# A decoder layer's attention: the copy of a head's values moves from VectorE to ScalarE, and the exponentials move behind a copy of probabilities

## What was changed

VectorE's `values(u)` is split. ScalarE's new `o_copy(u)` takes the copy out of bank 5, with the scale by the reciprocal for "m" and "x" heads, and signals that the bank is free. VectorE's `head_squares(u)` waits for that copy and squares the copied values; for "x" heads VectorE has nothing left to do here. The exponentials get an event of their own. They stood at the place of the scores, two units ahead; now they stand just behind the copy of the transposed probabilities of the unit two before. TensorE's order and VectorE's order stay as they were.

```diff
             two_ahead = max(at - 2, timed[u - 2][0]) if u >= 2 else at - 2
-            EVENTS += [(two_ahead, "scores", unit), (at - 0.1, "probabilities", unit),
+            exps_at = max(two_ahead, timed[u - 2][0] + 0.45) if u >= 2 else two_ahead
+            EVENTS += [(two_ahead, "scores", unit), (exps_at, "exps", unit), (at - 0.1, "probabilities", unit),
                        (at + 0.4, "transpose", unit), (at + 1.1, "values", unit)]
...
+            def o_copy(u):
+                kind, t, h = UNITS[u]
+                o = banks[5][:, 0:P]
+                act.wait_ge(o_done, u + 1)
+                if kind == "x":
+                    dst = OC[:, h, :]
+                    if t and h == 0:
+                        act.wait_ge(aux_done, JOB[("mix2T", t - 1)] + 1)
+                else:
+                    g = h + (4 if kind == "m" else 0)
+                    dst = O[t % 2][:, g, :]
+                    if t >= 2 and g == 0:
+                        act.wait_ge(aux_done, JOB[("mixT", t - 2, 1)] + 1)
+                if kind == "d":
+                    copy(dst, o, o_copied)
+                else:
+                    act.wait_ge(mixed_p, u + 1)
+                    copy(dst, o, o_copied, MS[:, 3, STEP0[u] % 16:STEP0[u] % 16 + 1])
...
-                if what == "scores":
+                if what == "exps":
                     exps(UNIT[arg])
+                elif what == "values":
+                    o_copy(UNIT[arg])
                 elif what == "transpose":
                     pt_copy(UNIT[arg])
...
-            def values(u):
+            def head_squares(u):
                 kind, t, h = UNITS[u]
-                o = banks[5][:, 0:P]
-                dve.wait_ge(o_done, u + 1)
...
-                if kind == "d":
-                    step(dve.tensor_copy(dst, o))
-                else:
-                    dve.wait_ge(mixed_p, u + 1)
-                    step(dve.tensor_scalar(dst, o, r, None, ALU.mult))
                 n, cols = power(("mix", t))
-                dve.tensor_tensor_reduce(out=SQ, in0=dst, in1=dst, scale=1.0 / P, scalar=RMS_EPS,
-                                         op0=ALU.mult, op1=ALU.add, accum_out=cols[:, g:g + 1]).then_inc(o_copied, 1)
                 dve.wait_ge(o_copied, u + 1)
+                step(dve.tensor_tensor_reduce(out=SQ, in0=v, in1=v, scale=1.0 / P, scalar=RMS_EPS,
+                                              op0=ALU.mult, op1=ALU.add, accum_out=cols[:, g:g + 1]))
```

More of the change, by code:

```diff
@@ L433, in build @@
         EVENTS.sort(key=lambda e: e[0])
-        for what in ("scores", "transpose", "values"):
+        for what in ("scores", "exps", "transpose", "values"):
             assert UNITS == [e[2] for e in EVENTS if e[1] == what]
@@ L1341, in probabilities @@
                                          PB[(s0 + 1) % 4][:, 0:n], ALU.mult, ALU.add).then_inc(mixed_p, 1)
-            def values(u):
+            def head_squares(u):
                 kind, t, h = UNITS[u]
-                o = banks[5][:, 0:P]
-                s0 = STEP0[u]
-                r = MS[:, 3, s0 % 16:s0 % 16 + 1]
-                dve.wait_ge(o_done, u + 1)
-                if kind == "x":
-                    dve.wait_ge(mixed_p, u + 1)
[L1351 to L1354, removed]
-                g = h + (4 if kind == "m" else 0)
-                dst = O[t % 2][:, g, :]
-                if t >= 2 and g == 0:
-                    dve.wait_ge(aux_done, JOB[("mixT", t - 2, 1)] + 1)
-                if kind == "d":
-                    step(dve.tensor_copy(dst, o))
-                else:
-                    dve.wait_ge(mixed_p, u + 1)
-                    step(dve.tensor_scalar(dst, o, r, None, ALU.mult))
+                g = h + (4 if kind == "m" else 0)
+                v = O[t % 2][:, g, :]
                 n, cols = power(("mix", t))
-                dve.tensor_tensor_reduce(out=SQ, in0=dst, in1=dst, scale=1.0 / P, scalar=RMS_EPS,
-                                         op0=ALU.mult, op1=ALU.add, accum_out=cols[:, g:g + 1]).then_inc(o_copied, 1)
                 dve.wait_ge(o_copied, u + 1)
+                step(dve.tensor_tensor_reduce(out=SQ, in0=v, in1=v, scale=1.0 / P, scalar=RMS_EPS,
+                                              op0=ALU.mult, op1=ALU.add, accum_out=cols[:, g:g + 1]))
                 if g == 7:
@@ L1435, in _ @@
                     probabilities(UNIT[arg])
-                elif what == "values":
-                    values(UNIT[arg])
+                elif what == "values" and arg[0] != "x":
+                    head_squares(UNIT[arg])
                 elif what == "norm_heads":
```

## The program it belongs to

```python
a1 = causal_attention(d_q[:, :, :, 0], d_k[:, :, :, 0], d_v, scale_d)
a2 = causal_attention(d_q[:, :, :, 1], d_k[:, :, :, 1], d_v, scale_d)
diff_out = rms_norm(a1 - lam * a2, diff_subln_g) * (1.0 - lam_init)
mla_out = rms_norm(causal_attention(q_m, k_m, v_m, ...), mla_out_norm_g)
mixed = jnp.concatenate([diff_out, mla_out], axis=-1)          # per token: 8 heads x 128
h = layer_norm(ALPHA * x + mixed @ w_o, ln1_g, ln1_b)
h = layer_norm(ALPHA * h + memory_attention(h, mem, ...), ln2_g, ln2_b)
h = layer_norm(ALPHA * h + moe_ffn(h, ...), ln3_g, ln3_b)
```

## The kernel as it stood

| what | before |
|---|---|
| median of 3 runs | 1089.27 us (1086.96 to 1089.74) |
| span of the profiled execution | 1086.2 us |
| TensorE busy, whole span | 1018.3 us (94%) |
| VectorE, ScalarE busy, whole span | 427.1 us, 187.5 us |
| TensorE busy, 140 to 420 us | 257.0 of 280 us |
| VectorE, ScalarE busy, 140 to 420 us | 133.1 us, 87.4 us |
| granted TensorE clock, 100 to 140 us, 180 to 220 us, 260 to 300 us | 1.00, 0.89, 0.96 |

### Profiler output for the unedited kernel

The page is one execution under the profiler, slowest core; times in us unless marked ns, Lnnn a source line. Parts: engine busy times, 40 slices in busy tenths (PEclk is TensorE's granted clock), DMA queues, the critical chain, the costliest instruction groups (busy, mean ns, idle before and its releaser), DMA issues.

```text
span 1086.2 us, 13247 instructions
## 1 busy us (share of the span) xinstructions
PE 1018.3 (94%) x4703; PEld 624.5 (57%) x4703; DVE 427.1 (39%) x978; ACT 187.5 (17%) x442; POOL 330.5 (30%) x387
## 2 busy tenths in 40 slices
PE   8999998999897989999999999999999999998586
PEld 3444754475646565455766676656666566664342
DVE  0234545456444436864534342322323223232057
ACT  0010133234323221011111111111111112111003
POOL 2001000020205151073444444443444344542014
PEclk9999999999999999999999999999999999999799
DMA  9900035100005406279999999999999999999886
GB/s 365 299 0 1 1 141 214 43 2 1 1 1 202 167 20 271 82 269 411 409 414 411 412 411 413 410 411 408 410 399 411 394 406 357 409 414 407 308 313 251
DMA packets 61500, 289.66 MB, mean 267 GB/s; under 512 B 14760, under 2 KB 16864, under 8 KB 37120
## 3 DMA queue, kind: packets, MB, share of 16 engines
q1 hardware_dynamic: 41920, 251.94, 58.1%
q0 software_dynamic: 16992, 35.71, 8.6%
q10 hardware_dynamic: 2528, 1.23, 0.5%
HBM read 276.74 MB, written 29.88 MB: 282 GB/s over the span
## 4 chain that ended last, share of the span: by engine, by line
PE 81%; DMA 8%; DVE 6%; issue 2%; POOL 1%; ACT 1%; SPq 0%; DVEq 0%; ACTq 0%; POOLq 0%
PE bank L2124 28%; PE bank L1763 19%; PE bank L2090 14%; PE bank L1944 5%; PE bank L1768 4%; DMA expert_slots<-in_exp_w_gate 3%; DMA expert_slots<-in_exp_w_up 3%; PE bank L1789 3%; PE bank L2019 3%; DMA expert_slots<-in_exp_w_down 3%; PE bank L1884 2%; DVE residual L1695 1%; PE bank L1935 1%; POOL residual L967 1%; PE bank L1868 1%
## 5 line engine op out<-in xcount | busy, mean ns | idle before, releaser
L2124 PE MATMUL bank<-expert_slots,proj 128*64 128x256 f32 (+1 forms) x1664 | 277.3, 383 | 8.1 <-DMA expert_slots<-in_exp_w_gate 7.0
L2124 PEld LDWEIGHTS bank<-expert_slots,proj 128*64 128x64 f32 (+1 forms) x1664 | 208.9, 162 | 78.2 <-issue 32.6
L903 POOL DMA_INDIRECT proj<-h_rows,mem_k_v x160 | 161.1, 1007 | 49.6 <-issue 41.8
L2090 PE MATMUL bank<-expert_slots,proj 128*64 128x512 f32 (+1 forms) x416 | 144.7, 628 | 15.5 <-DMA expert_slots<-in_exp_w_down 8.5
L803 POOL TENSOR_TENSOR rsqrt_io<-rsqrt_io,minus_half 128x1 f32<-128x1 f32 (+2 forms) x20 | 17.2, 859 | 358.1 <-DVE rsqrt_io L1390 150.2
L1455 DVE TENSOR_TENSOR proj<-proj,bank 128x256 f32<-128x256 f32 x53 | 22.3, 421 | 238.0 <-ACT proj L1090 237.9
L1763 PE MATMUL bank<-expert_slots,act_transposed 128*128 128x512 f32 (+2 forms) x280 | 115.9, 571 | 0.0
L2090 PEld LDWEIGHTS bank<-expert_slots,proj 128*64 128x64 f32 (+1 forms) x416 | 53.2, 168 | 85.1 <-issue 84.1
L1658 DVE STREAM_TRANSPOSE proj<-proj 128x1024 f32<-128x1024 f32 x48 | 97.7, 2035 | 2.0 <-DMA proj<-h_rows,mem_k_v 0.7
L996 ACT ACTIVATE proj<-bank 128x256 f32<-128x256 f32 (+4 forms) x111 | 45.6, 413 | 296.8 <-PE bank L1768 225.0
L1665 DVE COPY weights<-bank 128x512 f32<-128x512 f32 x49 | 33.9, 692 | 158.7 <-PE bank L2090 158.7
(11 more groups left out here) (292 smaller groups left out, 1100.8 us busy)
## 6 DMA issues: line engine op xcount, KB each, us to landing
expert_slots<-in_exp_w_gate SPq DMA_DIRECT2D x48, 1024.0 KB, 29.2
expert_slots<-in_exp_w_up SPq DMA_DIRECT2D x48, 1024.0 KB, 29.8
expert_slots<-in_exp_w_down SPq DMA_DIRECT2D x48, 1024.0 KB, 30.0
weights<-in_exp_w_down SPq DMA_DIRECT2D x16, 1024.0 KB
expert_slots<-y_rows SPq DMA_DIRECT2D x10, 1024.0 KB, 13.3
router_w_expert_ahead<-in_exp_w_gate SPq DMA_DIRECT2D x8, 1024.0 KB, 32.6
act_transposed<-in_exp_w_gate SPq DMA_DIRECT2D x8, 1024.0 KB, 31.9
act_transposed<-in_exp_w_up SPq DMA_DIRECT2D x8, 1024.0 KB, 32.5
```

The costliest lines, as they stand in the source:

```text
L903: pool.indirect_dma_start(out=XG[p][:, g * 256:(g + 1) * 256], out_offset=None, in_=h2_rows.rearrange("t (q d) -> (t q) d", q=4), in_offse ...
L2090: last = nc.tensor.matmul(y_banks(b)[i][r, :], HT[b % 2][:, c, r], SLOTS[w][1][:, c, i * 512:(i + 1) * 512], start=(c == 0), stop=(c == 1))
L2124: last = nc.tensor.matmul(banks[b % 2][r, g * F_EXP:(g + 1) * F_EXP], XGT[at(b)][:, c, r], gate_up_chunk(w, g, c), start=(c == 0), stop=(c ...
```

## Timing with the edit

The kernel now needs 0.91% less time.

The kernel takes 1079.95 us (median of 4 runs, 1078.91 to 1080.90) against 1088.37 us (4 runs, 1086.96 to 1089.74). The ratio is 0.9909, 95% interval 0.9887 to 0.9932: faster by 0.9%.

The account below looks back on a forecast made before the run. TensorE was taken to bound the touched part, busy 257.0 of 280 us. Of 7.4 + 5.4 = 12.8 us of waits, two thirds, 8.5 us, were to go: 1089.3 - 8.5 gives 1080.8 us, range 1073 to 1089 us.

Parts of the forecast that it names:

- 7.4 us behind the squares: Attention, 140 to 420 us: TensorE's largest named wait, for VectorE's squaring of a head's values, 7.4 us in 5 waits.
- 8.5 us of saved waits: TensorE's idle time, 140 to 420 us: two thirds of 12.8 us go, since next waits replace some.
- no credit for a better clock: Whole forecast: nothing was counted for a better clock.
- two thirds of 12.8 us: TensorE's waits for squares and probabilities' copy, 7.4 + 5.4 us: 8.5 us taken as saved.
- 5.4 us of products behind the probabilities' copy: Attention, 140 to 420 us: TensorE's waits for ScalarE's copy of transposed probabilities, 5.4 us in 6 waits.
- The way to the other side: Softmax serial over two heads: 1 us lost per 16 differential heads beyond the gain, about 1097 us; slower 0.09.
- The load on ScalarE: Moved copies in attention: estimated 0.3 us each, about 14 us for 48 heads, on an engine idle for most of it.

## Looking back

### Why the prediction was right in its time and wrong in its parts

**The main cause.** Two copies that free a PSUM bank for TensorE, that of a head's values and that of the transposed probabilities, mostly no longer stand behind work that waits for row maxima. From the first score product to the first shared-expert product the kernel takes 264.3 us instead of 274.9 us: 5.2 us of that are waits that went, 5.4 us are busy time, that is, the clock. The bank of the values cost TensorE 8.0 us of waits before (7.4 us behind the squares, 0.6 us behind a copy of a cross-attention head) and 2.0 us after. Both halves of the change are needed for the whole gain. With the copy on ScalarE but the exponentials at their old place the kernel was slower, 1094.7 us against 1089.9 us. With the new order but the copy on VectorE it took 1088.2 us, no difference; with the bank then signalled free ahead of the squares, 1085.0 us (ratio 0.9959), about half of the gain. With the copy on ScalarE and the exponentials behind it, but ahead of the probabilities' copy, it took 1086.6 us against 1093.8 us (ratio 0.9922). With all of the change the ratio is 0.9909, and 0.9899 in a second measurement.

The line that shows the queue best is ScalarE's wait for VectorE's maxima, 148 to 424 us of the kernel before (total us, times, longest us):

```profile
ACT proj L1027 <- DVE max_sum L1322: 87.6, 40, 8.4
```

After the change, 148 to 412 us:

```profile
ACT proj L1028 <- DVE max_sum L1345: 17.8, 10, 5.0
```

With the copy alone it was 88.6 us. With the new order alone it was 17.9 us, and the kernel gained nothing: VectorE's queue then held the values. ScalarE was not short of time, being busy for 84 of 275 us before; it stood still with a short copy behind it that TensorE needed. The Trainium skill, page "PSUM — Partial Sum Buffer", section "Engine vs sequencer instructions", says that the queues of ScalarE, VectorE and GpSimd are strictly first in, first out. The traces agree: with the copy alone, TensorE idled 2.45 us in front of a 0.36 us copy that was written behind two exponentials.

**The time was right, the sum was not.** The forecast was 1080.8 us in a range of 1073 to 1089 us, from 8.5 us of saved waits and no credit for a better clock; measured were 1079.95 us, 8.4 us less than before. The waits were named rightly, the saving was not sized rightly: two thirds of 12.8 us (7.4 us behind the squares, 5.4 us of products behind the probabilities' copy) were to go, and the idle time of TensorE fell by 5.2 us (23.6 to 18.3), two fifths. Of the 12.8 us themselves 2.9 us are left: 0.5 us for the copy of the values on ScalarE, 2.4 us for the probabilities' copy. But other waits grew by 4.7 us: transposes that wait for the probabilities' copy (0.9 to 2.5 us), products that wait for the values' copy of a cross-attention head (0.6 to 1.5 us), and transposes behind a row normalisation on ScalarE (none to 1.6 us) are 4.1 us of it. ScalarE's queue is now the one that is late, behind exponentials and behind row normalisations of 1.24 us each.

**What made up for it is the clock.** It had been put at nothing. In the same stretch the same products kept TensorE busy for 251.4 us before and 246.0 us after, because the time at half clock fell from 20.5 to 10.2 us. At one place 32 products took 5.37 us behind a gap of 2.28 us, and 3.74 us without the gap. The table of the kernel before shows a granted clock of 0.89 in its worst 40 us, and the forecast left it out. A second execution of the changed kernel had the same 10.2 us at the same work, and in that second measurement the mean granted clock of whole executions was 0.975 before (seven) and 0.980 after (four). So the clock's gain came again; the 20.5 us of the kernel before rest on one trace. What makes the half-clock time fall is not shown: with the order alone a gap of 2.26 us stayed at that place and no half clock followed (the 32 products took 3.74 us), while with the copy alone a gap of 2.45 us was followed by half clock (5.23 us).

**What took some of it back.** At the first expert product the changed kernel was 13.0 us ahead, at the end of the traces 8.7 us. That the time came out within 1 us of the forecast is therefore in part luck: too little from the waits, a gain from the clock that was not in the sum, and a loss further on. In seven of eight traces, the changed kernel's among them, TensorE issues slowly within the first expert item, with 4.7 to 6.1 us of idle time for which the profile names nothing; there the lead fell from 13.0 to 1.9 us. The one trace without it is that of the kernel before, and that one waits later, between 707 and 762 us, where 7.0 us of the lead came back. What causes either was not tried, so how much of the 4.3 us belongs to the change stays open; that the ratio is the same in a second measurement shows that the net gain does not hang on that pair of traces.

**The way to the other side did not open.** It was that the exponentials, put behind the transposes of the last but one head, make the softmax serial over two heads. The waits of transposes for VectorE's mixing are 0.9 us before and 1.0 us after. The load on ScalarE was sized well: 0.3 us were expected for a copy and about 14 us for 48 of them; a copy took 0.28 or 0.37 us, and ScalarE's busy time rose by 11.5 us (84.4 to 95.8).

### What to carry to other kernels

When an engine waits for a bank, look at what stands ahead of the freeing copy in its queue and what that waits for, before counting that engine's load. In this kernel the move to an engine with idle time helped only where the copy's place there was free too, so place and engine had to be changed together. Do not drop such a change because one half of it alone brings nothing: here one half alone brought nothing and the other did harm. Count as saved only what no other wait behind it takes over: here 5.2 of 12.8 us. And compare the busy time of the same work in the two traces as well as its idle time, since the granted clock can give as much as the waits do (here 5.4 and 5.2 us).

### What the runs showed of the hardware

A copy of 128x128 out of PSUM takes ScalarE 277 ns without and 367 ns with a scale column; VectorE took 348 ns with the scale. The Trainium skill, page "VectorE: DVE Perf Modes", section "The TRN2 errata — SBUF-src ops pay a fixed extra latency per instruction", gives 172 + FD/Accel cycles at 1.2 GHz for ScalarE from PSUM (FD the elements of a row); with Accel taken as 1 that is an estimate of 250 ns for 128 elements. The copy without a column is near it at 277 ns, the 90 ns for the column are not in it.

The half-clock time of the changed kernel in that stretch was 10.2 us in both of its traced executions, while the kernels of this study, which differ only in the order of the exponentials and in the engine and signal of small copies, lie between 10.2 and 23.9 us there. Over whole executions it is not fixed for a kernel: the mean granted clock of the kernel before lay between 0.974 and 0.983 over 27 executions on one chip.
